# Splitting the first two weight units of the dense feed-forward and of the second mixer into idle buffers

## The edit

The first two units of the dense stage and of the second mixer get their halves in columns 0 to 1023 and 2048 to 3071 of `yh` and `yl`, instead of in the ring of four; the ring's numbering shifts by two within the dense stage. `last_reader` gives the unit whose use frees the buffer. In `enter`, ScalarE makes the high halves of units 0 and 1 ahead of the norm of tile 0, VectorE makes their low halves ahead of the addition of tile 0's accumulator, and units 2 and 3 move forward.

```diff
         def halves(u):
 
+            if u in (BASE_FF, BASE_MIX[1]):
+                return yhf[:, 0:UNIT], ylf[:, 0:UNIT]
+            if u in (BASE_FF + 1, BASE_MIX[1] + 1):
+                return yhf[:, 2 * UNIT:3 * UNIT], ylf[:, 2 * UNIT:3 * UNIT]
             if u < BASE_MOE:
-                return w_hi[:, u % RH, :], w_lo[:, u % RH, :]
+                j = (u - 2 if BASE_FF <= u < BASE_MIX[1] else u) % RH
+                return w_hi[:, j, :], w_lo[:, j, :]
...
         def last_reader(u):
 
+            for first, free in ((BASE_FF, BASE_FF - U_OUT), (BASE_MIX[1], BASE_MIX[1] - 4)):
+                if first <= u < first + 2:
+                    return free
+                if first + 2 <= u < first + 6:
+                    return u - RH - 2 + 1
             n = u - BASE_MOE
...
             def enter(n, B):
 
                 norm_table(n)
+                hi(B, 0)
+                hi(B, 1)
                 norm(n, 0)
-                hi(B, 0)
+                hi(B, 2)
                 norm_hi(n, 0, 0)
-                hi(B, 1)
+                hi(B, 3)
                 norm_hi(n, 0, 1)
-                hi(B, 2)
                 norm(n, 1)
-                hi(B, 3)
                 for b in range(2):
                     norm_hi(n, 1, b)
...
             def enter(n, B):
 
+                lo(B, 0)
+                lo(B, 1)
                 add_acc(n, B, 0)
                 norm(n, 0)
-                lo(B, 0)
+                lo(B, 2)
                 norm_lo(n, 0, 0)
                 add_acc(n, B, 1)
-                lo(B, 1)
                 norm_lo(n, 0, 1)
-                lo(B, 2)
+                lo(B, 3)
                 norm(n, 1)
-                lo(B, 3)
                 for b in range(2):
                     norm_lo(n, 1, b)
```

## The computation

```python
for l in range(2):
    xn = rms_norm(h, norm_mix_g[l])
    h = h + hybrid_mixer(xn, ...)      # projections, attention, Fourier and RG-LRU branches,
                                       # w_branch, gates, then merged @ w_out
    xn = rms_norm(h, norm_ffn_g[l])
    if l % 2 == 0:
        h = h + swiglu(xn, ffn_w_gu[l // 2], ffn_w_down[l // 2])      # (silu(g) * u) @ w_down
    else:
        h = h + moe_swiglu(xn, router_w[l // 2], moe_w_gu[l // 2], moe_w_down[l // 2])
return rms_norm(h, final_g)
```

## Where the time went without the edit

| what | value |
|---|---|
| time, median of 3 | 1135.92 us |
| profiled execution | 1134.26 us, span 1132.4 us |
| TensorE matmul busy | 1108.6 us (98%) |
| VectorE busy | 870.5 us (77%) |
| ScalarE busy | 721.1 us (64%) |
| high half of a unit, L501 on ScalarE | 1059 ns mean |
| low half of a unit, L880 on VectorE | 1230 ns mean |
| chain that ended last | PE 84%, DVE 8%, ACT 4%, issue 2%, DMA 2% |
| TensorE busy, 237 to 243 us and 445 to 451 us | 5.14 and 5.15 of 6.00 us |
| TensorE clock granted in both stretches | 1.00 |

### Its profile

One profiled execution on the slowest core, in us unless ns is written; L12 is line 12 of the kernel. 1 busy time (PEld: TensorE's weight loads), 2 busy tenths in 40 slices (PEclk: granted clock), 3 DMA queues, 4 the chain that ended last, 5 costly groups with the idle time before them and its releaser, 6 DMA issues.

```text
span 1132.4 us, 19283 instructions
## 1 busy us (share of the span) xinstructions
PE 1108.6 (98%) x6872; PEld 972.3 (86%) x6872; DVE 870.5 (77%) x1064; ACT 721.1 (64%) x978; POOL 52.5 (5%) x29
## 2 busy tenths in 40 slices
PE   7999999999999999999999999999999999999996
PEld 5989989979999997989989988888788888888884
DVE  5875885865553457666785767999999999999996
ACT  5467664464444445456765356888878788887874
POOL 0200000000000000200000000101010101001010
PEclk9999999999999999999999998999999999999998
DMA  9955445556555756845445569999999999999951
GB/s 284 252 170 163 133 147 189 178 169 209 186 164 172 220 186 170 242 150 183 133 131 187 167 219 371 360 395 340 373 354 360 373 341 386 337 391 335 389 216 40
DMA packets 139500, 276.47 MB, mean 244 GB/s; under 512 B 26608, under 2 KB 26928, under 8 KB 139440
## 3 DMA queue, kind: packets, MB, share of 16 engines
q1 hardware_dynamic: 137136, 267.26, 70.3%
q0 software_dynamic: 2304, 8.39, 2.1%
HBM read 273.52 MB, written 2.10 MB: 243 GB/s over the span
## 4 chain that ended last, share of the span: by engine, by line
PE 84%; DVE 8%; ACT 4%; issue 2%; DMA 2%; SPq 0%; DVEq 0%; ACTq 0%; POOLq 0%
PE ps L1423 26%; PE ps L1425 25%; PE ps L1424 25%; DVE w_lo L880 2%; PE ps L1578 1%; ACT w_hi L501 1%; PE ps L1731 1%; DMA gates<-hn_rows,slot_row 1%; DVE gates L892 1%; PE ps L1804 1%; DMA raw<-in_w_in_dram 1%; PE ps L1606 1%; PE ps L1552 1%; ACT p_t L675 1%; PE ps L1717 1%
## 5 line engine op out<-in xcount | busy, mean ns | idle before, releaser
L880 DVE TENSOR_TENSOR w_lo<-raw,w_hi 128x1024 fp32r<-128x1024 f32 x272 | 330.5, 1230 | 157.4 <-ACT w_hi L501 154.4
L501 ACT ACTIVATE w_hi<-raw 128x1024 fp32r<-128x1024 f32 x272 | 285.9, 1059 | 183.4 <-PE ps L1425 178.1
L1423 PE MATMUL ps<-xh,w_hi 128*128 128x256 f32 x960 | 274.5, 286 | 0.0
L1424 PE MATMUL ps<-xl,w_hi 128*128 128x256 f32 x960 | 271.6, 283 | 0.0
L1425 PE MATMUL ps<-xh,w_lo 128*128 128x256 f32 x960 | 271.6, 283 | 0.0
L1423 PEld LDWEIGHTS ps<-xh,w_hi 128*128 128x128 f32 x960 | 184.1, 192 | 2.6 <-issue 2.1
L1424 PEld LDWEIGHTS ps<-xl,w_hi 128*128 128x128 f32 x960 | 184.1, 192 | 0.4
L1425 PEld LDWEIGHTS ps<-xh,w_lo 128*128 128x128 f32 x960 | 184.0, 192 | 0.0
L1423 PE MATMUL ps<-w_hi,xh 128*128 128x512 f32 x448 | 178.1, 398 | 5.0 <-DVE w_lo L880 2.6
L1424 PE MATMUL ps<-w_lo,xh 128*128 128x512 f32 x448 | 174.8, 390 | 0.0
L1425 PE MATMUL ps<-w_hi,xl 128*128 128x512 f32 x448 | 174.7, 390 | 0.0
(11 more groups left out here) (229 smaller groups left out, 1561.5 us busy)
## 6 DMA issues: line engine op xcount, KB each, us to landing
mix<-in_moe_w_gu_dram SPq DMA_DIRECT2D x112, 512.0 KB, 7.4
raw<-in_w_in_dram SPq DMA_DIRECT2D x96, 512.0 KB, 4.2
raw<-in_moe_w_gu_dram SPq DMA_DIRECT2D x80, 512.0 KB, 5.6
mix<-in_moe_w_down_dram SPq DMA_DIRECT2D x80, 512.0 KB, 5.5
raw<-in_ffn_w_gu_dram SPq DMA_DIRECT2D x48, 512.0 KB, 4.3
raw<-in_w_branch_dram SPq DMA_DIRECT2D x24, 512.0 KB, 4.3
raw<-in_ffn_w_down_dram SPq DMA_DIRECT2D x24, 512.0 KB, 4.6
raw<-in_w_out_dram SPq DMA_DIRECT2D x16, 512.0 KB, 3.9
```

The source lines that it names most:

```text
L501: act.activation(halves(u)[0], src, ACT.Copy).then_inc(hi_done, 1)
L880: dve.tensor_tensor(w_l, place(u)[0], w_h.bitcast(F32), ALU.subtract).then_inc(lo_done, 1)
L1423: mm(dst, ah, bh, start=first, stop=False, skip_group_check=True)
L1424: mm(dst, ah, bl, start=False, stop=False, skip_group_check=True)
```

## On the chip

The changed kernel takes 1130.01 us (median of 22 runs, 1128.27 to 1135.01); the kernel before, run beside it, takes 1135.37 us (22 runs, 1131.00 to 1137.33). The two medians are 5.36 us apart. The profiled execution of the changed kernel took 1132.52 us, 1.74 us less than that of the kernel before.

What follows compares the result with a forecast made beforehand. TensorE, 98% busy, was taken to bound the kernel. Per entry 1.35 us of gaps less 0.65 us of delayed addition gave 0.7 us, for two entries 1.4 us: 1134.5 us expected, range 1132.9 to 1136.2.

Steps and rivals of the forecast that it cites:

- One term of the sum: Entries of dense stage and second mixer: 1.35 us of gaps less 0.65 us delay, net 0.7 each, 1.4 us for two.
- the gaps between the products: First token tile's four products at each entry: TensorE loses 0.9, 0.3 and 0.2 us, 1.35 us, all closed by the change.
- the most that the two entries could hold: Dense stage's and second mixer's entries, same pattern of gaps: at most 2.7 us lie there.
- the delay of the addition: VectorE at each entry: early low halves start the accumulator's addition about 0.65 us late, and TensorE stands still for it.
- the case that the addition isn't delayed: At both entries: no delay of the accumulator's addition, so 2.7 us gained, faster by over 0.2%; chance 0.20.
- earlier splits and loads of later units: Weights of units 4 to 7, behind the entries: no TensorE gap waits for them, so counted as nothing.
- run-to-run clock: The prediction names no clock effect in any stage and has no term for it in its sum.

## Review

### Why the prediction was wrong

The forecast was 1134.5 us with a range from 1132.9 to 1136.2, a gain of 1.4 us; measured were 1130.01 us against 1135.37 us, a ratio of 0.9961 (0.9952 to 0.9970), 4.4 us. The direction and the mechanism were right. One term of the sum was too small: the entries gave 2.5 us and not 1.4. And one term was missing: the clock of a stage that the change doesn't touch, to which most of the other 1.9 us is put down below, by an estimate.

**Main cause: TensorE no longer stands still between the first products of a stage, worth 2.5 us for two entries.** TensorE multiplies the first token tile by each unit of weights in turn, and each product needs the unit's low half, the remainder that VectorE makes from the raw weights. In the dense entry the first token tile's first to fourth products took 6.82 us before (starts at 237.46 and 244.28 us) and 5.01 us after (238.91 and 243.92 us), because the low halves of the first two units are made before they are needed and those of the third and fourth follow earlier. Less the delay of the accumulator's addition, which now waits behind two low halves, the entry is 1.27 us shorter, the second mixer's 1.24 us. The two profiled executions, both with a mean granted clock of 0.992, bear this out: the changed kernel's began 0.91 us late because its first weights landed later, it gained 2.51 us at the entries and 0.21 us in the routing stage (18.67 us against 18.88), 1.81 us in sum, and it was 1.74 us faster. Three more runs agree. With only the dense entry changed, its products took 5.01 us again, and the second mixer's entry waited for its low halves as before (0.77 and 0.16 us). With the clock held up by more transposes in the routing stage of both kernels, they took 1134.32 and 1131.84 us, 2.48 us apart (means 2.26), so a gain of 4.4 us by the change's own work is not borne out. With 2.5 us of transposes added to the changed kernel behind both entries it took 1136.57 us, no less than the kernel before beside it (1135.68).

**Step that failed: the gaps between the products, put at 1.35 us per entry, were 1.81 us.** The prediction put 2.7 us as the most that the two entries could hold; the products came 1.81 and 1.76 us closer together, 3.6 us. It reckoned 0.9, 0.3 and 0.2 us lost before the second, third and fourth product (its unrounded rows give 1.32), because it priced an unhindered product at 1.5 us and the eight transposes ahead of the fourth at 1.0 us. Both prices were too high: behind one another, products start 1.36 us apart (240.40 to 241.76), and the fourth product starts 0.80 us after the transposes' first (243.12 to 243.92). Taken as the spacing before less the spacing after, the gap ahead of the second product was 0.93 us (2.42, 1.49), ahead of the third 0.38 (1.74, 1.36), ahead of the fourth 0.50 (2.66, 2.16). A gap costs the restart too, which disappears with it: the first three of the third product's six matmuls take 0.76 us from start to start in the kernel before (241.62 to 242.38) and 0.68 in the changed one (241.76 to 242.44). The Trainium skill (TensorE: Matmul & The Clock Gate, section "Step-by-step: what each phase is for") says that a lone matmul pays for draining the array while in a stream the drain overlaps the next one; no run here shows the drain itself, since the profile models the ends of matmuls.

**Right: the delay of the addition.** The prediction let VectorE's two early low halves push the accumulator's addition back by 0.65 us, at TensorE's cost. The addition was 0.60 us late and the transposes behind it 0.54. With one of the two low halves moved behind the addition, the addition came 0.46 us earlier at the first entry and 1.05 us earlier, in total, at the second. So by the traces a better order would have had about 1 us more. The forecast gave 0.20 to a gain of over 0.2%, but for the case that the addition isn't delayed; it was delayed, and the gain was 0.39% for other reasons.

**Right, as far as shown: earlier splits and loads of later units add nothing.** With the dense entry alone changed, its fourth product, the second mixer's fourth product and the routing stage's addition were 1.35, 1.37 and 1.38 us earlier than before: the gain stayed the same over more than 400 us.

**Second step that failed: run-to-run clock, put at nothing.** In the routing stage, which assigns the tokens to the experts, TensorE's clock falls to 0.50 in some executions, and the same work then took 18.88 us instead of 15.28. The forecast started from three runs within 1.1 us of each other; 22 runs of the kernel before spread over 6.3 us. Of the 22 runs of the changed kernel 12 had a mean clock of 0.993 or more, of 80 runs of the kernel before, taken with the experiments, 14; for the 22 runs beside the changed kernel the clocks are not on record. Those 12 have a median of 1129.0 us, the other 10 of 1132.9 us, so by an estimate from these figures this difference in shares moves its mean by about (0.545 - 0.175) x 3.9 = 1.4 us; 4.4 less 1.4 is 3.0 us, near the 2.5 us of the entries.

**What stays open.** Why the first 22 runs had the high clock so often isn't settled. In a repeat, 3 of 12 runs had it and the gain was 2.7 us (ratio 0.9976, 0.9962 to 0.9990), which leans to a matter of those runs. Reaching the stage 0.9 us later with the kernel before (2 of 12), 2.5 us later with the changed kernel (1 of 12) and 2.5 us earlier with the old entries and less work (4 of 12) gives no rule. Nor does the moment counted from an execution's start: the routing stage's addition came at 670.05 us in an execution that kept its clock and at 670.13 us in one that lost it. The kernel before itself had the high clock in 4 of 34, 7 of 23 and 3 of 23 runs in the three groups of experiments, each of which ran on another chip, so the chip is a rival that no run separates. That the change itself makes the high clock somewhat more frequent is not excluded.

### What to carry to other kernels

A stage's first operands can be prepared in buffers that happen to be idle at its start, while the engines that prepare them wait for the end of the stage before. What is placed ahead of an in-order engine's next critical instruction must end before that instruction's input is ready, or the remainder is paid (0.54 us of 1.81 here). Size a gap by the same instructions run without it: the idle time recorded ahead of the dense entry's products was 0.75 + 0.16 = 0.91 us, and rounded prices gave 1.35, where 1.81 us disappeared. Before believing a difference of a few tenths of a per cent, split the runs of both kernels by mean granted clock.

### What the hardware showed that was not expected

TensorE's clock was granted at 0.50, 1.2 of 2.4 GHz, in the routing stage of the kernel before, behind some ten microseconds of narrow products (8 and 64 columns) mixed with 128-column transposes, in which the profile has TensorE busy for 3.65 to 4.00 of each 4 us; against an execution that kept its clock this cost 3.6 us. With 30 more such transposes among the narrow products none of 11 runs of the kernel before had a mean clock under 0.993, where 66 of 80 had without them, and none of 11 of the changed kernel, where 19 of 34 had. The kernel before was 0.15% faster for doing more work (ratio 0.9985, 0.9973 to 0.9997). The Trainium skill (TensorE: Matmul & The Clock Gate, section "What's actually happening") says that the throttled clock is the default state and activity releases it; the runs with more transposes agree, with a granted clock of 1.00 from 684 to 688 us where the kernel before had 0.50.
